# Down-projection weights issued from ScalarE's DMA queue instead of SyncE's, later in the visit in front

## The chip, the cores and the metric

The kernel runs on one core of a Trainium2 chip. The metric is the device time of one execution in microseconds (us). Before the change it is 2698.66 us, the median of three runs (2696.80 to 2702.49).

## The reference

One step of a one-layer encoder trunk over 576 tokens (512 of a prompt and 64 of a running stream), with width 2048. A projection feeds four mixers (SSD, HGRN2, forgetting attention, RG-LRU); their outputs go through `w_out` and are added to x. Then comes the part in which the change lies, a gated feed-forward with width 5632:

```
h2 = rms(x, ln2)
x  = x + (silu(h2 @ w_gate) * (h2 @ w_up)) @ w_down
```

All weights and activations are float32. The kernel splits each operand of a product into a high part (rounded to the engine's fp32r format) and a low part (the rest), and adds three products: high by high, high by low, low by high.

## The kernel before, in words

**Visits.** The feed-forward is a row of 82 units or visits, u = 0 to 81. The first 44 (UG) compute gate and up columns; the last 38 are the down projection, called t = u - 44 = 0 to 37 here. Each visit multiplies two by two blocks by a Strassen-like scheme with seven products, at positions 0 to 6. TensorE does all products in one long row, `product(s)`, with s counting products. Each product is a chain of matmuls [128 x 128] by [128 x 288], three for each pair of rows.

**Pairs.** The 22 pairs of rows of the gated result are written to `glu_spill` in HBM and come back as `dx_hi` and `dx_lo` (1 MB each, so 2 MB for a pair) into six slots. A down visit works on the pairs that are in the slots then, a window given by the list FIRST:

```
FIRST = (0, 0, 1, 2, 4, 6, 9, 10, 11, 12, 13, 15, 18, 19, 20, 21, 22, 24, 30, 30, 30, 30)
```

Pair m is used in visits FIRST[m] to FIRST[m] + 7. So the number of pairs in the visits t = 0 to 37 is 2 3 4 4 5 5 6 6, 4 4 4 5 5 6 5 6, 6 5 5 5 5 5 6 5, 6 6 5 4 3 2 5 5, 4 4 4 4 4 4. A product has three matmuls for each pair. There are eight accumulators, one for each block of 256 output columns, and the visits go round them: in t = 0 to 7 ScalarE copies the sums from PSUM into `acc` (`first_visit`), and from t = 8 on VectorE adds to them.

**Pair loads.** Pairs 0 to 5 are loaded around visit 43 and 44. Pair m from 6 on goes into the slot of pair m - 6 and is loaded by SyncE (`load_pair`, line 647) when the visit FIRST[m - 6] + 7 has ended, that is, at the start of the visit behind it: t = 8 (two pairs), 9, 10, 12, 14, 17, 18, 19, 20, 21, 23, 26, 27, 28 and 29.

**Weights.** The weights of a visit lie in `f_raw`, two buffers used in turn. A down visit loads 2 halves of 128 KB for each of its pairs (line 617), that is 256 to 768 KB for a half, in rows of 1 KB. ScalarE makes the high parts (`f_hi`, `hi_of`), VectorE the low parts (`f_lo`, `lo_of`). Four of the seven products need sums of weights, which VectorE makes (`combine`, into `s_buf` or back into `f_raw`).

**Order of the work.** Every engine runs its own list in order, with semaphores between them. ScalarE in step s makes `f_hi` of product s + 2, which waits until product s - 1 has ended; then it evacuates PSUM. VectorE in step s first adds the sums of product s - 1 that are due, then makes the `combine` that is due, then `f_lo` of product s + 2. At positions 3, 4 and 5 of a visit the `combine` is that of the next visit, and the first of them waits for the next visit's weights (`f_raw` loaded, line 2185). Product s on TensorE waits for its `f_lo`.

**SyncE's list.** For each u: `next_unit(u)` waits until the low part of the last product of visit u is made (`lo_by_dve`) and then loads the weights of visit u + 2, into the same buffer; then come the spills of the gated result, the pair loads that are due and `x_back`, a block of the residual (`load_x`). All are in one queue, in this order.

Of the kernel before, what the change touches and what calls it, by code (L numbers as in the profile page):

```python
# [12 lines left out]
P = 128  # L13
# [42 lines left out]
def column_of(kind, n, part):  # L56
    return {"B": W_B + n * P, "C": W_C + n * P, "x0": W_X + 2 * n * P, "x1": W_X + (2 * n + 1) * P,
            "z0": W_Z + 2 * n * P, "z1": W_Z + (2 * n + 1) * P,
            "q": W_BQ + n * P, "f": W_BF + n * P, "i": W_BI + n * P, "g": W_BG + n * P,
            "cq": W_CQ + n * P, "ck": W_CK + n * P, "cv": W_CV + n * P, "cg": W_CG + n * P,  # L60
            "dx": W_DX + n * P, "dg": W_DG + n * P}[part]
# [84 lines left out]
UG = FF // P  # L146
UD = KT // 2
FIRST = (0, 0, 1, 2, 4, 6, 9, 10, 11, 12, 13, 15, 18, 19, 20, 21, 22, 24, 30, 30, 30, 30)
SLOTS = 6
U_ALL = UG + FIRST[-1] + UD  # L150
# [17 lines left out]
def order_of(u):  # L168
    return IN_UNIT1 if u == 1 else IN_FIRST if u < UG else IN_SECOND


def start_of(u):

    return 7 * u + (u > 0)


def at_step(s):

    if s < 8:
        return 0, s  # L180
    u, i = divmod(s - 1, 7)
    return u, order_of(u)[i] if u < U_ALL else 0


def step_of(u, p):
    return start_of(u) + order_of(u).index(p)


def split(s):

    return s - 3
# [11 lines left out]
def window_of(u):  # L203

    t = u - UG
    inside = [m for m, f in enumerate(FIRST) if f <= t < f + UD]
    return inside[0], inside[-1] + 1
# [54 lines left out]
def hybrid_layer(nc, a, o):  # L262
# [4 lines left out]
    with ctx:  # L267
# [10 lines left out]
        def at(offset, name, shape, dt=F32):  # L278

            with ExitStack() as stack:  # L280
                if offset:
                    stack.enter_context(nc.sbuf_tensor(f"below_{name}", [P, offset // 4], F32))
                return stack.enter_context(nc.sbuf_tensor(name, shape, dt))
# [78 lines left out]
        f_raw = [at(i * 178176, f"f_raw{i}", [P, 32 * P]) for i in range(2)]  # L362
# [128 lines left out]
        S = {}  # L491
# [48 lines left out]
        def _(sp):  # L540
# [22 lines left out]
            for c, (t_0, n) in enumerate(CHUNKS):  # L563
                src = a["x_prompt"][0, t_0:t_0 + n, :] if c < 4 else a["x_sample"][0]
# [4 lines left out]
            for n, (kind, unit, pt, u) in enumerate(BLOCKS):  # L569
                if n >= 2:  # L570
                    sp.wait_ge(S["lo_done"], 2 * n - 2)
                dst = raw[n % 2][:, :].rearrange("p (k c) -> p k c", c=P)
# [4 lines left out]
                else:  # L577
                    c0 = column_of(kind, unit, pt)
# [24 lines left out]
            w_gate = a["w_gate"][0].rearrange("(k p) c -> p k c", p=P)  # L603
            w_up = a["w_up"][0].rearrange("(k p) c -> p k c", p=P)

            def load_unit(u):
                loaded = S[f"f_raw{u % 2}_loaded"]
                if u < UG:
                    dst = f_raw[u % 2][:, :].rearrange("p (k i c) -> p k i c", i=2, c=P)
                    for i, w in enumerate((w_gate, w_up)):  # L610
                        sp.dma_start(dst[:, :, i, :], w[:, :, u * P:(u + 1) * P]).then_inc(loaded, 16)
                else:
                    (j0, j1), c0 = window_of(u), (u - UG) % UD * 2 * P
                    dst = f_raw[u % 2][:, 0:4 * (j1 - j0) * P].rearrange("p (h j c) -> p h j c", h=2, c=2 * P)
                    src = a["w_down"][0][2 * j0 * P:2 * j1 * P, c0:c0 + 2 * P].rearrange("(j h p) c -> h p j c", h=2, p=P)
                    for h in range(2):
                        sp.dma_start(dst[:, h], src[h]).then_inc(loaded, 16)

            def next_unit(u):

                sp.wait_ge(S["lo_by_dve"], split(step_of(u, 6)) if u else 4)
                if u + 2 < U_ALL:
                    load_unit(u + 2)

            def spill_x(n):
# [41 lines left out]
            load_w_out(N1 + 3)  # L667
            sp.wait_ge(S["norm_lo"], KT)
            load_unit(0)
            for n in range(N1 + 4, N1 + N2):  # L670
                load_w_out(n)
                spill_x(n - N1 - 4)
            for n in range(N2 - 4, len(WOUT_SUMS)):
                spill_x(n)
            sp.wait_ge(S["half_used"], 2 * (N1 + N2))
            load_unit(1)
            for u in range(U_ALL):
                if u == UG - 1:
# [496 lines left out]
        def _(act):  # L1175
# [329 lines left out]
            for task, after in zip(ORDER, ORDER[1:] + [("end",)]):  # L1505
                if task[0] == "half":
                    _, n, h = task
# [10 lines left out]
                else:  # L1518
                    _, kind, n, s, u = task
# [32 lines left out]
            def hi_of(s):  # L1552

                u, p = at_step(s)
                if s >= PRODUCTS:
                    return
                if p in (1, 2, 3, 4):
                    act.wait_ge(S["s_made"], 4 * u - 4 + {1: 2, 2: 1, 3: 3, 4: 4}[p])
                else:
                    act.wait_ge(S[f"f_raw{u % 2}_loaded"], 32 * (u // 2 + 1))  # L1560
                act.wait_ge(S["f_used"], {8: 5, 9: 7, 10: 6}.get(s, s - 2))
                own.tell(fn(tiles(f_hi[slot_of(s)], u), source(u, p), ACT.Copy), "f_hi_done")

            def x_hi(k, halves=(0, 1)):

                src = input_of(k)
                for b in halves:
                    act.wait_ge(S["x_made"], 8 * k + 4 * b + 4 if k < 4 else (37, 33, 35, 39)[k - 4] + b)
                    if k == 0:
                        act.wait_ge(S["lo_done"], 2 * (N1 + N2))  # L1570
                    elif k == 1:
                        act.wait_ge(S["half_used"], 2 * (N1 + N2))
                    elif k > 3:
                        act.wait_ge(S["x_made"], 38 if k == 4 else 36 if k < 7 else 39 + b)
                        act.wait_ge(S["in_lo"], 8)
                    if k == 5:
                        act.wait_ge(S["f_used"], 6)
                    elif k == 7:
                        act.wait_ge(S["in_lo"], 10)
                    own.tell(fn(part_at(HI_AT[k])[:, 4 * b:4 * b + 4, :], src[:, 4 * b:4 * b + 4, :], ACT.Copy), "in_hi")  # L1580

            def glu_hi_of(j):

                act.wait_ge(S["t_made"], 4 * j + 4)
                if j > 0:
                    act.wait_ge(S["glu_spilled"], 32 * j)
                own.tell(fn(glu_hi[:, :, :], glu_t[:, 1:8, :], ACT.Copy), "in_hi")

            def evacuate_unit(u, p):

                if p == 0:
                    act.wait_ge(S["f_used"], step_of(u, 0) + 1)
                    if u > 1:
                        act.wait_ge(S["u_evac"], evac(u - 1) + 1)
                    own.tell(fn(p1_sb[:, :], psum_of(u, X), ACT.Copy), "banks_copied")
                elif p == 5:
                    act.wait_ge(S["f_used"], step_of(u, 5) + 1)
                    if u >= 2:
                        act.wait_ge(S["glu_spilled"], 32 * (u // 2))
                    fn(glu(u, 0), psum_of(u, X), ACT.Silu)  # L1600
                if p == (4 if u == 1 else 5):
                    act.wait_ge(S["u_evac"], evac(u) + 4)
                    own.tell(fn(glu(u, 1), glu(u, 1), ACT.Silu), "x_taken")

            def first_visit(u, p):

                dst = acc[u - UG]
                if p in (0, 3, 5, 6):
                    act.wait_ge(S["f_used"], step_of(u, p) + 1)
                    if p == 0:  # L1610
                        copied = fn(dst[:, 4, :], psum_of(u, X), ACT.Copy)
                    elif p == 3:
                        copied = fn(dst[:, 3:6:2, :], psum_two(u, Z), ACT.Copy)
                    elif p == 5:
                        copied = fn(dst[:, 0, :], psum_of(u, X), ACT.Copy)
                    else:
                        copied = fn(dst[:, 1:3, :], psum_two(u, Z), ACT.Copy)
                    own.tell(copied, "banks_copied")
# [45 lines left out]
            hi_of(9)  # L1664
            x_hi(4)

            for s in range(8, PRODUCTS):
                if s == 9:

                    evacuate_unit(1, 0)  # L1670
                hi_of(s + 2)
                if s in (8, 9, 10):
                    x_hi(s - 3)
                if s > 9:
                    u, p = at_step(s - 1)
                    if u < UG:
                        evacuate_unit(u, p)
                    elif u < UG + UD:
                        first_visit(u, p)
                u, i = divmod(s - 1, 7)  # L1680
                if i == 1 and u % 2 == 0 and u <= UG:
                    glu_hi_of(u // 2 - 1)
                if s - 1 in OUT_AT:
                    out_copy(*OUT_AT[s - 1])
# [15 lines left out]
        def _(dve):  # L1700
# [438 lines left out]
            for task in ORDER:  # L2139
                if task[0] == "stage":  # L2140
                    _, kind, n, s, u = task
                    mixers[kind](n, s, u)
# [298 lines left out]
```

## Time and profile before

| | |
|---|---|
| median of three runs | 2698.66 us |
| profiled execution | 2696.0 us |
| its span | 2694.3 us |
| granted TensorE clock, mean | 0.994 |
| TensorE busy (PE) | 2630.0 us, 98% |
| weight loads into TensorE (PEld) | 2566.3 us, 95% |
| VectorE (DVE) | 1690.9 us, 63% |
| ScalarE (ACT) | 1107.3 us, 41% |
| GpSimd (POOL) | 361.7 us, 13% |

The span is the time from the first to the last instruction in the profile; the execution's own time is 1.7 us longer. Busy time is the share in which an engine runs instructions; registers, semaphores and DMA issues are not counted. The down projection takes the time from about 2166 us to the end. SPq and ACTq are the DMA queues that SyncE and ScalarE issue to. In a row of the timeline the first two numbers are start and duration in us, and brackets give the idle time in front of the instruction and what ended it. "To landing" is the time from the issue of a DMA until its last byte has been counted.

### The profile page before, as it was taken

The numbers are of one execution on the slowest core, as the hardware profiler recorded it, in microseconds if no ns is written. First come the engines' busy times: TensorE is split into PE (matmuls) and PEld (weight loads), VectorE is DVE, ScalarE is ACT, GpSimd is POOL, SyncE is SP. The second block draws the span as 40 slices with busy tenths as digits, with TensorE's granted clock in tenths as the row PEclk, the third lists the DMA queues.
The fourth block names the chain that finished last, engine by engine and source line by source line (L and its number), as shares of the span: only waits on it lengthen the run. The fifth ranks groups of instructions, "written<-read, shape, count | busy, mean of one in ns | idle before, by whom it ended". The sixth has DMA issues, their size and how long they took to land.

```text
span 2694.3 us, 45642 instructions
## 1 busy us (share of the span) xinstructions
PE 2630.0 (98%) x19315; PEld 2566.3 (95%) x19315; DVE 1690.9 (63%) x2319; ACT 1107.3 (41%) x1533; POOL 361.7 (13%) x167
## 2 busy tenths in 40 slices
PE   8999999999999999999999999999999989999998
PEld 8999999998888999989999999999999989999998
DVE  5835444421122653388777777777777766888787
ACT  5334555444334632254444444343434344333333
POOL 3443222222222333300000000000000000000000
PEclk9999999999999999999999999999999999999999
DMA  7322222222222364224444444444444474656443
GB/s 228 81 68 78 69 74 71 71 78 60 66 59 72 117 185 121 81 70 141 140 140 141 140 140 140 141 140 141 140 141 141 142 272 147 237 189 224 165 167 106
DMA packets 417333, 345.05 MB, mean 128 GB/s; under 512 B 15424, under 2 KB 395564, under 8 KB 416556
## 3 DMA queue, kind: packets, MB, share of 16 engines
q1 hardware_dynamic: 400500, 328.83, 40.3%
q10 hardware_dynamic: 16632, 13.31, 1.6%
q8 instruction: 154, 2.52, 0.4%
q14 instruction: 47, 0.39, 0.0%
HBM read 275.54 MB, written 66.58 MB: 127 GB/s over the span
## 4 chain that ended last, share of the span: by engine, by line
PE 53%; DVE 2%; DMA 1%; issue 1%; ACT 0%; SPq 0%; DVEq 0%; ACTq 0%
PE pair L761 53%; DMA f_raw<-in_w_down_dram 1%; DVE f_lo L1705 0%; DVE gx_hi L1705 0%; DVE s_buf L1705 0%; PE pair L1161 0%; DVE xq L1713 0%; DVE gx_th L1705 0%; DMA out_dram<-y_tok 0%; DVE xq L1705 0%; DVE glu_t L1705 0%; ACT f_hi L1179 0%; DVE acc L1705 0%; DVE glu_lo L1705 0%; DVE f_raw L1705 0%
## 5 line engine op out<-in xcount | busy, mean ns | idle before, releaser
L761 PE MATMUL pair<-gx_lo,f_hi 128*128 128x288 f32 x2520 | 545.2, 298 | 8.4 <-ACT pre L1179 4.4
L761 PE MATMUL pair<-gx_hi,f_hi 128*128 128x288 f32 x2424 | 520.3, 295 | 0.0
L1179 ACT ACTIVATE f_hi<-f_raw 128x1024 fp32r<-128x1024 f32 (+5 forms) x328 | 292.9, 894 | 531.8 <-PE pair L761 526.5
L761 PE MATMUL pair<-h_hi,w_hi 128*128 128x288 f32 x2208 | 489.2, 301 | 7.2 <-DVE h_lo L1705 2.7
L761 PE MATMUL pair<-h_hi,w_lo 128*128 128x288 f32 x2208 | 478.7, 296 | 0.0
L761 PE MATMUL pair<-h_lo,w_hi 128*128 128x288 f32 x2208 | 478.5, 296 | 0.0
L713 POOL TENSOR_TENSOR w_lo<-raw,w_hi 128x1024 fp32r<-128x1024 f32 x138 | 343.4, 2491 | 774.1 <-ACT w_hi L1179 773.4
L761 PEld LDWEIGHTS pair<-gx_lo,f_hi 128*128 128x128 f32 x2520 | 418.1, 189 | 9.0 <-ACT pre L1179 4.7
L761 PE MATMUL pair<-gx_lo,f_lo 128*128 128x288 f32 x1424 | 421.2, 296 | 0.0
L761 PEld LDWEIGHTS pair<-gx_hi,f_hi 128*128 128x128 f32 x2424 | 398.6, 188 | 0.0
L761 PE MATMUL pair<-dx_hi,f_hi 128*128 128x288 f32 x1232 | 367.7, 298 | 14.0 <-DVE f_lo L1705 9.1
L761 PEld LDWEIGHTS pair<-h_hi,w_hi 128*128 128x128 f32 x2208 | 357.5, 189 | 12.7 <-issue 7.7
L761 PE MATMUL pair<-dx_lo,f_hi 128*128 128x288 f32 x1232 | 365.2, 296 | 0.0
L761 PE MATMUL pair<-dx_hi,f_lo 128*128 128x288 f32 x1232 | 364.9, 296 | 0.0
L1705 DVE TENSOR_TENSOR f_lo<-f_raw,f_hi 128x1024 fp32r<-128x1024 f32 (+5 forms) x328 | 331.4, 1011 | 52.0 <-ACT f_hi L1179 51.8
L761 PEld LDWEIGHTS pair<-h_hi,w_lo 128*128 128x128 f32 x2208 | 358.2, 189 | 0.0
L761 PEld LDWEIGHTS pair<-h_lo,w_hi 128*128 128x128 f32 x2208 | 357.9, 189 | 0.1
L1179 ACT ACTIVATE f_hi<-s_buf 128x1024 fp32r<-128x1024 f32 (+5 forms) x243 | 216.7, 892 | 341.2 <-PE pair L761 334.6
L1705 DVE TENSOR_TENSOR f_lo<-s_buf,f_hi 128x1024 fp32r<-128x1024 f32 (+5 forms) x243 | 245.9, 1012 | 132.6 <-ACT f_hi L1179 131.3
L761 PE MATMUL pair<-gx_hi,f_lo 128*128 128x288 f32 x1048 | 308.1, 294 | 0.0
L761 PEld LDWEIGHTS pair<-gx_lo,f_lo 128*128 128x128 f32 x1424 | 270.6, 190 | 0.0
L761 PEld LDWEIGHTS pair<-dx_hi,f_hi 128*128 128x128 f32 x1232 | 233.4, 189 | 17.0 <-ACT acc L1179 7.0
(226 smaller groups left out, 2985.8 us busy)
## 6 DMA issues: line engine op xcount, KB each, us to landing
raw<-in_w_in_dram SPq DMA_DIRECT2D x52, 1024.0 KB, 5.7
f_raw<-in_w_gate_dram SPq DMA_DIRECT2D x44, 1024.0 KB, 5.7
f_raw<-in_w_up_dram SPq DMA_DIRECT2D x44, 1024.0 KB, 9.4
glu_spill<-glu_hi SPq DMA_DIRECT2D x22, 1008.0 KB, 3.8
glu_spill<-glu_lo SPq DMA_DIRECT2D x22, 1008.0 KB, 3.8
dx_hi<-glu_spill SPq DMA_DIRECT2D x22, 1008.0 KB, 7.1
dx_lo<-glu_spill SPq DMA_DIRECT2D x22, 1008.0 KB, 9.1
f_raw<-in_w_down_dram SPq DMA_DIRECT2D x28, 640.0 KB, 6.4
```

The source lines that it names most:

```text
L713: pool.tensor_tensor(lo, src, hi.bitcast(F32), ALU.subtract).then_inc(S["lo_done"], 1)
L761: return nc.tensor.matmul(out, lhsT, rhs, start=start, stop=stop, **kw)
L1179: return nc.scalar.activation(out, in_, f, **kw)
L1705: return V.tensor_tensor(out, x, y, op)
```

## The change

SyncE's list keeps the loads of gate and up weights and loses those of the down weights, with their waits. `next_unit(u)` now waits and loads only while u + 2 < 44. ScalarE gets `load_down(u)`, with the same wait (the count of low parts), the same two DMAs and the same semaphore. It is called in the step of the first product of the visit in front, behind that step's `f_hi` and the evacuation. Pair loads, spills and `x_back` stay in SyncE's queue.

```diff
             def load_unit(u):
-                loaded = S[f"f_raw{u % 2}_loaded"]
-                if u < UG:
-                    dst = f_raw[u % 2][:, :].rearrange("p (k i c) -> p k i c", i=2, c=P)
-                    for i, w in enumerate((w_gate, w_up)):
-                        sp.dma_start(dst[:, :, i, :], w[:, :, u * P:(u + 1) * P]).then_inc(loaded, 16)
-                else:
-                    (j0, j1), c0 = window_of(u), (u - UG) % UD * 2 * P
-                    dst = f_raw[u % 2][:, 0:4 * (j1 - j0) * P].rearrange("p (h j c) -> p h j c", h=2, c=2 * P)
-                    src = a["w_down"][0][2 * j0 * P:2 * j1 * P, c0:c0 + 2 * P].rearrange("(j h p) c -> h p j c", h=2, p=P)
-                    for h in range(2):
-                        sp.dma_start(dst[:, h], src[h]).then_inc(loaded, 16)
+                dst = f_raw[u % 2][:, :].rearrange("p (k i c) -> p k i c", i=2, c=P)
+                for i, w in enumerate((w_gate, w_up)):
+                    sp.dma_start(dst[:, :, i, :], w[:, :, u * P:(u + 1) * P]).then_inc(S[f"f_raw{u % 2}_loaded"], 16)
 
             def next_unit(u):
 
-                sp.wait_ge(S["lo_by_dve"], split(step_of(u, 6)) if u else 4)
-                if u + 2 < U_ALL:
+                if u + 2 < UG:
+                    sp.wait_ge(S["lo_by_dve"], split(step_of(u, 6)) if u else 4)
                     load_unit(u + 2)
 
...
+            def load_down(u):
+
+                act.wait_ge(S["lo_by_dve"], split(step_of(u - 2, 6)))
+                (j0, j1), c0 = window_of(u), (u - UG) % UD * 2 * P
+                dst = f_raw[u % 2][:, 0:4 * (j1 - j0) * P].rearrange("p (h j c) -> p h j c", h=2, c=2 * P)
+                src = a["w_down"][0][2 * j0 * P:2 * j1 * P, c0:c0 + 2 * P].rearrange("(j h p) c -> h p j c", h=2, p=P)
+                for h in range(2):
+                    act.dma_start(dst[:, h], src[h]).then_inc(S[f"f_raw{u % 2}_loaded"], 16)
+
             for s in range(8, PRODUCTS):
...
                 u, i = divmod(s - 1, 7)
+                if i == 0 and UG <= u + 1 < U_ALL:
+                    load_down(u + 1)
                 if i == 1 and u % 2 == 0 and u <= UG:
                     glu_hi_of(u // 2 - 1)
```

## Rows read from the trace of the kernel before

**Rows 1.** Busy us by window: PE, PEld, DVE, ACT, POOL, clock, DMA share, GB/s.

```profile
2140.00:2180.00 40.00, 35.67 (x250) 34.68 (x249) 24.06 (x39) 15.99 (x27) 0.00 (x0) 0.96 0.73 287
...
2205.00:2564.00 359.00, 358.86 (x2707) 358.42 (x2706) 281.35 (x372) 141.34 (x199) 0.00 (x0) 1.00 0.56 189
...
2540.00:2580.00 40.00, 35.21 (x260) 34.81 (x259) 29.28 (x53) 14.13 (x26) 0.00 (x0) 0.98 0.69 249
```

**Rows 2.** Waits of SyncE's queue, 2110 to 2694 us: total, times, longest.

```profile
SPq L617 <- DVE f_lo L1705: 390.1, 38, 15.7
```

**Rows 3.** Timeline of SyncE's queue around the start of visit t = 18.

```profile
2412.73 0.95 SPq L617 DMA_DIRECT2D f_raw<-in_w_down_dram  x2
2416.48 0.34 SPq L647 DMA_DIRECT2D dx_hi<-glu_spill  x1
```

**Rows 4.** Timeline of ScalarE in visit t = 18.

```profile
2416.54 0.74 ACT L1179 ACTIVATE f_hi<-s_buf 128x640 fp32r<-128x640 f32 x1 [1.28 <-PE pair L761]
...
2426.49 0.74 ACT L1179 ACTIVATE f_hi<-f_raw 128x640 fp32r<-128x640 f32 x1 [1.26 <-PE pair L761]
```

**Rows 5.** Timeline of VectorE in visit t = 18: the next visit's first sum.

```profile
2422.03 0.82 DVE L1705 TENSOR_TENSOR s_buf<-f_raw 128x640 f32<-128x640 f32 x1
```

**Rows 6.** Timeline of ScalarE in a visit of four pairs, t = 27.

```profile
2550.00 0.63 ACT L1179 ACTIVATE f_hi<-s_buf 128x512 fp32r<-128x512 f32 x1 [1.38 <-PE pair L761]
...
2557.95 0.52 ACT L1179 ACTIVATE f_hi<-f_raw 128x384 fp32r<-128x384 f32 x1 [0.97 <-PE pair L761]
```

**Rows 7.** Timeline of VectorE and TensorE where a load came late, t = 2.

```profile
2197.88 0.69 DVE L1705 TENSOR_TENSOR s_buf<-f_raw 128x512 f32<-128x512 f32 x1 [5.00 <-DMA f_raw<-in_w_down_dram]
...
2199.33 0.37 PE L761 MATMUL pair<-dx_hi,f_hi 128*128 128x288 f32 x1 [3.16 <-DVE f_lo L1705]
```

**Rows 8.** DMA issues: second halves of weight loads; us to landing comes last.

```profile
f_raw<-in_w_down_dram SPq DMA_DIRECT2D x1, 640.0 KB, 7.0
...
f_raw<-in_w_down_dram SPq DMA_DIRECT2D x1, 768.0 KB, 7.5
...
f_raw<-in_w_down_dram SPq DMA_DIRECT2D x1, 512.0 KB, 5.2
...
f_raw<-in_w_down_dram SPq DMA_DIRECT2D x1, 256.0 KB, 3.3
```

**Rows 9.** DMA issues of the two pairs at 2276.75, 2277.13 and 2277.61 us.

```profile
dx_hi<-glu_spill SPq DMA_DIRECT2D x1, 1008.0 KB, 4.6
...
dx_lo<-glu_spill SPq DMA_DIRECT2D x1, 1008.0 KB, 6.7
...
dx_hi<-glu_spill SPq DMA_DIRECT2D x1, 1008.0 KB, 8.7
```

**Rows 10.** Timeline of both queues: a weight load and a store, near 2619 us.

```profile
2618.67 0.92 SPq L617 DMA_DIRECT2D f_raw<-in_w_down_dram  x2
...
2619.47 0.36 ACTq L1633 DMA_DIRECT2D out_dram<-y_tok  x1
```

**Rows 11.** DMA issues: stores at 2615.88 us, alone, and at 2619.47 us.

```profile
out_dram<-y_tok ACTq DMA_DIRECT2D x1, 256.0 KB, 2.0
...
out_dram<-y_tok ACTq DMA_DIRECT2D x1, 256.0 KB, 6.2
```

**Rows 12.** Timeline of SyncE's queue and VectorE in visit t = 29.

```profile
2569.40 0.34 SPq L647 DMA_DIRECT2D dx_hi<-glu_spill  x1
...
2576.42 0.83 DVE L1705 TENSOR_TENSOR s_buf<-f_raw 128x640 f32<-128x640 f32 x1 [4.49 <-DMA f_raw<-in_w_down_dram]
```

**Rows 13.** Windows behind the late load of t = 2; columns as in rows 1.

```profile
2199.30:2202.00 2.70, 2.67 (x13) 2.70 (x14) 2.48 (x4) 0.00 (x0) 0.00 (x0) 0.61 0.08 14
2202.00:2204.50 2.50, 2.50 (x16) 2.50 (x15) 0.69 (x1) 0.74 (x2) 0.00 (x0) 0.74 0.85 186
```

**Rows 14.** Timeline of SyncE's queue and VectorE in visit t = 0.

```profile
2165.82 0.32 SPq L647 DMA_DIRECT2D dx_hi<-glu_spill  x1
...
2173.77 0.55 DVE L1705 TENSOR_TENSOR s_buf<-f_raw 128x384 f32<-128x384 f32 x1
```

## The prediction

> **What bounds the kernel now.** The busy shares of the page come first (PE 98%), then the busy time of the engines by stretch. The reader is to see that in the middle of the down projection, 2205 to 2564 us, TensorE is busy 358.86 of 359.00 us [rows 1]: nothing waits there, so nothing is to be gained there. TensorE stands still at the stage's two ends only: 4.33 us in 2140 to 2180 and 4.79 us in 2540 to 2580 [rows 1], where visits have few pairs and loads come late. SyncE's own waits look large (390.1 us before the weight loads, 38 times [rows 2]), but SyncE is idle by nature: that wait says how early it stands ready, not that anything is late.
>
> So the question is only how much slack a weight load has today, and what is left of it.
>
> **When the load starts.** Take the visit of five pairs (t = 18) that starts at 2416.48, when ScalarE and the pair load are both let go. Today SyncE issues its load of the next visit's weights at 2412.73 [rows 3], 3.75 us before the visit starts, for the wait is over as soon as the low part of the last product in front is made, two products ahead. The change asks for the same count, but ScalarE comes to it only behind its f_hi of the step, which waits for the end of the visit in front: it runs 0.74 us from 2416.54 [rows 4], so the load starts at 2417.28, 0.80 us after the visit's start and 4.55 us later than now. The same holds in all 38 visits (0.7 us after the start with four pairs, plus 0.63 for ScalarE's copy to acc in the first eight). The wait in ScalarE's queue costs nothing: the product that it has just waited for needed the count.
>
> **When it is needed.** VectorE's first sum of the next weights stands in its queue ahead of the f_lo of this visit's sixth product. Today it runs at 2422.03 [rows 5], 5.55 us into the visit, though the weights landed earlier. The sixth product itself starts at about 2426.43 (ScalarE's next f_hi starts 0.06 behind each product's start [rows 4]), 9.95 us into the visit; with four pairs 7.9 us (five products from 2550.00 to 2557.95 [rows 6]), with three 5.95 by the same proportion. From landing to that product it took 1.45 us where a load did come late, four pairs behind four: the sum at 2197.88, TensorE at 2199.33 [rows 7]. Each pair more in the sum or the f_lo adds 0.13 (0.82 against 0.69 us, [rows 5, 7]): 1.71 for five behind five, 1.84 for six behind five.
>
> **Alone, a load just fits.** The second half of a load is issued some 0.45 us behind the first and lands 7.0 us later with five pairs, 7.5 with six, 5.2 with four, 3.3 with two [rows 8]; so the whole takes 7.45, 7.95, 5.65 and 3.75 us, and about 4.7 with three, between its neighbours. Five behind five: 0.80 + 7.45 + 1.71 = 9.96 against 9.95. The slack is used up, no more. Late are t = 3 (five behind four, with the acc copy: 0.7 + 0.63 + 7.45 + 1.58 - 7.9 = 2.5), t = 4 (0.6), t = 5 (1.3), with about 2 us in all for a colder clock and some tenths in t = 11 and 30: 6.6 us.
>
> **But it is no longer alone.** A pair of 2 MB is let go at the start of the visit [rows 3]. Today the weights are 3.75 us ahead of it. After the change the pair is 0.8 us ahead of the weights. This happens in 15 visits: t = 8 (two pairs), 9, 10, 12, 14, 17 to 21, 23, 26 to 29. Two pairs that went out into idle queues at 2276.75 show what a pair costs: its four halves' first three landed 4.6, 7.1 and 9.6 us after the first issue (issues at 2276.75, 2277.13, 2277.61, plus [rows 9]), so 2.1 us of latency and 2.5 us for each half. Weights behind one pair land 7.1 us plus their own time without latency (3.55 for four pairs, 5.35 for five, 5.85 for six, 2.6 for three, 1.65 for two) into the visit. Bounds for this: from below, no delay by the pair at all (0.8 + the time alone); from above, one MB more in front (2.5 us in each of 15 visits, 37 us in all). I take "behind the pair", by the nearest row of two queues: a store of 256 KB on ScalarE's queue took 2.0 us alone and 6.2 us [rows 11] when it went out 0.8 us behind a weight load of SyncE's [rows 10]. ScalarE's queue was not served first.
>
> TensorE's wait in each, landing + way - start of the sixth product:
> t = 8: 12.05 + 3.55 + 1.45 - 7.9 = 9.1; t = 9: 10.65 + 1.45 - 7.9 = 4.2; t = 10 (five behind four): 12.45 + 1.58 - 7.9 = 6.1.
> t = 12, 14, 21, 23 (six behind five): 12.95 + 1.84 - 9.95 = 4.85, four times 19.4.
> t = 17 to 20 (five behind five): 12.45 + 1.71 - 9.95 = 4.2, four times 16.8.
> t = 26 (four behind five) 10.65 + 1.58 - 9.95 = 2.3; t = 27 (three behind four) 9.7 + 1.32 - 7.9 = 3.1; t = 28 (two behind three) 8.75 + 1.06 - 5.95 = 3.9.
> t = 29 waits already: visit starts at 2569.40, the weights come at 2576.42, 7.0 us in [rows 12]; then 12.45, so 5.4 more.
> Sum 70.3 us.
>
> **The clock.** After the wait of 3.16 us at 2199.33 [rows 7] the granted clock was 0.61 for 2.7 us and 0.74 for 2.5 us [rows 13], the lower of the two levels (1.2 of 2.4 GHz) for most of it: 5.2 us x (1 - 0.67) would be 1.7; counted by its 29 matmuls [rows 13] at 0.132 us (15 of them fill a product of 1.99 us in t = 18), 1.4 us were lost. VectorE is behind at that time too, so a part may be hidden; bounds 0 and 1.7. I take 1.4 in the 14 visits that stood still for the first time: 19.6 us.
>
> **The start.** Weights for t = 1 are summed at 2173.77 today; after the change they go out just behind the fourth pair (2165.82 [rows 14]) and land at 2165.82 + 7.1 + 2.6 = 2175.5, 1.8 us late, and the next two follow that shift: 2 us, between 0 and 9 (if the loads for t = 2 and 3 fall wholly behind pairs five and six).
>
> **Edits at nothing.** Two DMA issues on ScalarE, 0.95 us by SyncE's row [rows 3], 38 times: ScalarE waits 1.2 us before its next f_hi [rows 4], which covers them; uncovered they would be 36 us, and a little of that may show in visits of two or three pairs, which wait for loads anyway. SyncE's 38 waits go; the pairs were not held by them (both conditions come true at the same start), except the third pair, which needs no hurry. x_back goes out in mid visit; at worst its 0.6 MB (1.4 us) stands in front of the weights' tail in six visits, 8 us.
>
> A rule of the Trainium skill speaks against the change: DMA: Bandwidth & Descriptors, "Issuing engines are not separate DMA queues", says that DMAs of ScalarE and SyncE end on the same 16 engines and interleave, so a second issuing engine saves issue time alone. The store of [rows 11] agrees in that it gained nothing. By even interleaving, weights and pair at half speed each, t = 8 and 9 come out some 6 us better and the rest as it is; by the row's order it is the sum above.
>
> **Sum.** 70.3 + 19.6 + 6.6 + 2 = 98.5 us. The profiled execution took 2696.0 us (span 2694.3), 2.7 below the median 2698.66; it becomes about 2795, the median about 2797.
>
> **Rivals.**
> 1. The pair doesn't hold the weights up (ScalarE's queue gets its full rate at once). For it: two queues, and the weights' engine share alone is low. Against: [rows 11], and that 2 MB more are moved in those very microseconds. Then only the visits whose next has more pairs wait: t = 10 by 1.8, six behind five by 0.6 four times, t = 29 by 0.9, with 6.6 and 2 from above: 14 us, 2713.
> 2. In between: weights and pair share so that the weights land 2 us sooner and half of the clock loss is hidden by VectorE: 98.5 - 28 - 10 = 60, 2759.
> 3. Worse: weights move in rows of 1 KB (256 columns of 4 bytes), pairs in rows of 8 KB (7 x 288 values); if turns are taken row by row in the start, too, the start costs 9, x_back 8, and mixing costs some 0.7 us in each of 15 visits: 98.5 + 7 + 8 + 10 = 123, 2822.
> 4. The other side: ScalarE's queue is served ahead of SyncE's, so that the weights for t = 3, which stood behind two pairs until 2197.88, come in time, and the wait of 3.16 us with its 1.4 of clock goes: up to 4.6 us, 2694. It decides only if a load of five pairs lands within 7.4 us of its issue in all visits with a pair, and t = 3 to 5 and 10 find 1 to 2 us that no row shows.
> That the change doesn't do what it says would show as no change; the diff leaves no room for it but a wait hidden twice.
>
> **How the numbers follow.** Forecast 0.62, rival 1 0.12, rival 2 0.13, rival 3 0.08, rival 4 0.03, no change 0.02. I predict 2797. From 2735 to 2830 leaves out rival 1, 4 and no change (0.17) and a little of 3. No change is within 0.2%, 5.4 us, which is about what a measurement can tell: faster 0.03, within 0.02, slower 0.95.
>
> **What would show it.** Right: ScalarE's issues 0.8 us into each visit; VectorE's first sum waiting for f_raw's DMA in the 15 named visits, TensorE idle 4 us before the sixth product and nowhere between; the clock below 1 behind each. Wrong: f_raw landing within 8 us of the start although a pair is in flight (rival 1), or the waits there but the products not late, which would mean slack in f_lo that I have not counted.

## The result and the profile after

The change costs time: 2831.40 us median (2829.52 to 2833.33, four runs) against 2700.18 us for the kernel before in the same call, ratio 1.0487 (95% interval 1.0470 to 1.0504). The direction and the mechanism of the forecast held; the size did not. 2797 us were predicted, and 2831.4 us lie above the range's upper end of 2830.

The profiled execution has a span of 2827.3 us, 133.0 longer than before. TensorE's line of busy times and the chain of waits by engine, from the page of the kernel after:

```profile
PE 2663.9 (94%) x19315; PEld 2596.6 (92%) x19315; DVE 1690.1 (60%) x2319; ACT 1107.5 (39%) x1533; POOL 361.7 (13%) x167
...
PE 47%; DMA 8%; DVE 3%; ACT 1%; issue 0%; ACTq 0%; DVEq 0%
```

The same 19315 matmuls keep TensorE busy for 33.9 us more (2630.0 before), at a mean granted clock of 0.972 (0.994 before): that is the clock. The other 99.1 us are idle time. DMA, 1% of the chain before, is 8% of it now. Windows of the kernel after (columns as in [rows 1]): the middle from t = 3 to the end of t = 27 (the same visits as the second row there), and two stretches behind the wait in t = 12:

```profile
2218.00:2684.00 466.00, 386.86 (x2700) 383.25 (x2700) 279.79 (x370) 140.87 (x197) 0.00 (x0) 0.90 0.43 145
...
2385.30:2388.00 2.70, 2.61 (x11) 2.62 (x12) 2.70 (x5) 0.00 (x0) 0.00 (x0) 0.50 0.02 6
2388.00:2391.00 3.00, 3.00 (x14) 3.00 (x14) 2.01 (x3) 0.84 (x1) 0.00 (x0) 0.50 0.00 0
```

The middle, where TensorE had stood still for 0.14 us [rows 1], now has 79 us of idle time in 466, and the mean clock there is 0.90. Behind a wait the clock is at the lower level (0.50, so 1.2 GHz) for 5.7 us. Waits of the last stage, in the kernel after (total, times, longest):

```profile
PE pair L753 <- DVE acc L1708: 93.0, 15, 9.6
PE pair L753 <- DVE f_lo L1708: 20.2, 7, 10.7
...
DVE s_buf L1708 <- DMA f_raw<-in_w_down_dram: 148.3, 33, 10.9
```

Fifteen times TensorE waits for an acc of VectorE (its addition of a product's sums, which frees the PSUM bank), once in each of the 15 visits that a pair goes into, called pair visits here. Timeline of the kernel after, at the start of the stage and then in visit t = 18 (answers to [rows 14] and [rows 3 to 5]):

```profile
2168.63 0.32 SPq L639 DMA_DIRECT2D dx_hi<-glu_spill  x1
2168.73 0.38 ACTq L1666 DMA_DIRECT2D f_raw<-in_w_down_dram  x1
...
2185.38 0.56 DVE L1708 TENSOR_TENSOR s_buf<-f_raw 128x384 f32<-128x384 f32 x1 [8.71 <-DMA f_raw<-in_w_down_dram]
2186.42 0.58 PE L753 MATMUL pair<-dx_hi,f_hi 128*128 128x288 f32 x1 [10.73 <-DVE f_lo L1708]
...
2486.16 0.32 SPq L639 DMA_DIRECT2D dx_hi<-glu_spill  x1
2486.22 0.74 ACT L1171 ACTIVATE f_hi<-s_buf 128x640 fp32r<-128x640 f32 x1 [1.24 <-PE pair L753]
2486.25 0.96 ACTq L1666 DMA_DIRECT2D f_raw<-in_w_down_dram  x2
...
2497.93 0.83 DVE L1708 TENSOR_TENSOR s_buf<-f_raw 128x640 f32<-128x640 f32 x1 [6.14 <-DMA f_raw<-in_w_down_dram]
2498.67 0.82 DVE L1708 TENSOR_TENSOR f_lo<-s_buf,f_hi 128x640 fp32r<-128x640 f32 x1
2499.41 0.75 DVE L1708 TENSOR_TENSOR acc<-acc,pair 128x576 f32<-128x576 f32 x1
...
2500.21 0.40 PE L753 MATMUL pair<-dx_hi,f_hi 128*128 128x288 f32 x1 [4.14 <-DVE acc L1708]
```

In t = 18 the pair goes out 0.09 us ahead of the weights, the weights are there 11.77 us into the visit, and TensorE starts its sixth product 2.28 us later. What the two queues moved meanwhile (q1 is SyncE's, q10 ScalarE's; packets, MB, share of 16 engines), while the pair is under way, in two us out of that, and then behind the pair:

```profile
q1 hardware_dynamic: 263, 1.90, 77.3%
q10 hardware_dynamic: 328, 0.34, 19.5%
...
q1 hardware_dynamic: 84, 0.68, 85.4%
q10 hardware_dynamic: 80, 0.08, 14.3%
...
q1 hardware_dynamic: 6, 0.01, 0.7%
q10 hardware_dynamic: 974, 0.97, 94.3%
```

The first two rows are 2488.16 to 2494.16, the next 2491.16 to 2493.16, the last 2494.16 to 2497.16. In two us the queues move 84 and 80 packets, nearly the same count, but 0.68 and 0.08 MB: a packet of the pair is 8 KB, one of the weights 1 KB. So the pair gets 1.90 of 2.24 MB, 85%, and the weights' bulk, 0.97 MB, moves when the pair is done. The Trainium skill, DMA: Bandwidth & Descriptors, "Queues, rings and completion order", says that each DMA engine takes turns between the queues packet by packet; equal counts agree with it, though no run here shows whether what that page calls a packet is what the profile counts as one.

The visits, each measured from ScalarE's first f_hi of one to that of the next (us, before and after):

| visits | before | after | longer by |
|---|---|---|---|
| t = 0, 1, 2 | 11.62, 10.84, 16.04 | 21.03, 17.49, 11.29 | 11.3 in all |
| t = 8, 9, 10 | 11.13, 11.17, 11.42 | 23.70, 18.96, 20.31 | 12.6, 7.8, 8.9 |
| t = 12, 14 | 13.85, 13.94 | 22.62, 22.31 | 8.8, 8.4 |
| t = 17 to 20 | 13.94, 13.94, 13.88, 13.89 | 21.41, 19.85, 20.56, 22.95 | 7.5, 5.9, 6.7, 9.1 |
| t = 21, 23 | 13.85, 13.94 | 24.14, 22.11 | 10.3, 8.2 |
| t = 26 to 29 | 13.94, 11.14, 8.33, 11.87 | 19.87, 17.50, 16.17, 16.80 | 5.9, 6.4, 7.8, 4.9 |
| t = 3, 4, 5, 11, 30 | | | 1.4, -0.1, 0.6, -0.2, -0.5 |

The 15 pair visits make 119.0 us, the start 11.3. All others are within 0.5 us of before. The stretch ahead of the stage is 2.8 us longer here, and what comes behind the start of t = 37 is 1.9 us shorter; between the executions of all runs below the stretch ahead differs from before by -0.5 to 2.8 us.

### The profile page after: what moved, and what is told of

It is laid out like the page before. It is cut to its first block, busy times and chain, and to the rows that moved or that the text cites. A ratio compares the mean times of both kernels' runs of the same rounds, so it can differ in the third digit from the quotient of the medians.

```text
span 2827.3 us, 45640 instructions
## 1 busy us (share of the span) xinstructions
PE 2663.9 (94%) x19315; PEld 2596.6 (92%) x19315; DVE 1690.1 (60%) x2319; ACT 1107.5 (39%) x1533; POOL 361.7 (13%) x167
## 4 chain that ended last, share of the span: by engine, by line
PE 47%; DMA 8%; DVE 3%; ACT 1%; issue 0%; ACTq 0%; DVEq 0%
PE pair L753 46%; DMA f_raw<-in_w_down_dram 8%; DVE f_lo L1708 1%; ACT f_hi L1171 1%; DVE xq L1716 0%; DVE acc L1708 0%; DVE s_buf L1708 0%; PE pair L1153 0%; DVE gx_hi L1708 0%; DVE gx_lo L1708 0%; DVE gx_th L1708 0%; DVE xq L1708 0%; DVE gx_tl L1708 0%; ACT L1171 0%; DVE f_raw L1708 0%
## 5 line engine op out<-in xcount | busy, mean ns | idle before, releaser
L753 PE MATMUL pair<-dx_hi,f_hi 128*128 128x288 f32 x1232 | 382.8, 311 | 114.6 <-DVE acc L1708 93.0
L753 PE MATMUL pair<-dx_lo,f_hi 128*128 128x288 f32 x1232 | 377.4, 306 | 0.0
L753 PE MATMUL pair<-dx_hi,f_lo 128*128 128x288 f32 x1232 | 376.4, 306 | 0.0
L753 PEld LDWEIGHTS pair<-h_hi,w_hi 128*128 128x128 f32 x2208 | 357.5, 189 | 12.6 <-issue 7.7
L753 PEld LDWEIGHTS pair<-dx_hi,f_hi 128*128 128x128 f32 x1232 | 246.1, 200 | 120.6 <-DVE acc L1708 96.6
```

The source lines that it names most:

```text
L753: return nc.tensor.matmul(out, lhsT, rhs, start=start, stop=stop, **kw)
```

## The experiments

Each run is given with its ratio to the kernel before in the same call and the 95% interval.

**1. The same load times from SyncE's queue.** The weights go back into SyncE's queue, at the end of its turn, behind the pair that is due at the visit's start (and in t = 9, 17 and 20 behind x_back). The main lines of the edit; `load_down` moves into SyncE's list:

```diff
+                sp.wait_ge(S["f_used"], start_of(u - 1))
...
+                    sp.dma_start(dst[:, h], src[h]).then_inc(S[f"f_raw{u % 2}_loaded"], 16)
...
+                if u != UG - 1 and UG <= u + 2 < U_ALL:
+                    load_down(u + 2)
...
-                    act.dma_start(dst[:, h], src[h]).then_inc(S[f"f_raw{u % 2}_loaded"], 16)
...
-                if i == 0 and UG <= u + 1 < U_ALL:
-                    load_down(u + 1)
```

> The down weights go back into SyncE's queue, but are issued at the time of the changed kernel: behind the pairs due at the start of the visit. Theory (the time of the issue and the 2 MB pair in front of it cost the time, the queue doesn't): about as slow as the changed kernel, 2820 to 2850 us, and VectorE's first sum waits for f_raw in the same 15 visits. Rival (ScalarE's queue is itself slow, or is served last): the time of the kernel before, 2700 us, or at most the 15 us that the later issue alone would cost.

Measured 2826.43 us (2825.33 to 2827.54), 1.0476 (1.0455 to 1.0497). Timeline of SyncE's queue and TensorE in its t = 18:

```profile
2481.83 0.34 SPq L649 DMA_DIRECT2D dx_hi<-glu_spill  x1
...
2482.74 1.24 SPq L625 DMA_DIRECT2D f_raw<-in_w_down_dram  x2
...
2496.47 0.61 PE L766 MATMUL pair<-dx_hi,f_hi 128*128 128x288 f32 x1 [4.73 <-DVE acc L1710]
```

One queue, where the weights must stand behind the pair, loses the same: 4.73 us of wait here, 90.2 us in all. So the late issue costs the time, and the other queue does not give it back.

**2. ScalarE's queue, but early.** The load is issued behind the sixth product, one visit sooner.

```diff
-                if i == 0 and UG <= u + 1 < U_ALL:
-                    load_down(u + 1)
+                if i == 5 and UG <= u + 2 < U_ALL:
+                    load_down(u + 2)
```

> The down weights stay in ScalarE's queue, but their call stands at the sixth product of the visit two in front, where SyncE's wait used to come true, some 4 us before the visit in front starts. Theory: the time of the kernel before, 2695 to 2706 us, no wait for f_raw in t = 4 to 28. Rival (ScalarE's queue is slow or served last): still 2760 us or more.

Measured 2705.48 us (2701.53 to 2708.34), 1.0025 (1.0014 to 1.0036): 125.9 us of the loss are gone. What stays in the visits sits in t = 9 (7.8 us longer than before) and t = 29 (3.2); the start, t = 0 to 2, takes 38.4 us (38.5 before). Timeline in t = 9: weights, pair, VectorE's first sum, first in the kernel before, then in this one:

```profile
2285.09 0.38 SPq L617 DMA_DIRECT2D f_raw<-in_w_down_dram  x1
...
2287.88 0.34 SPq L647 DMA_DIRECT2D dx_hi<-glu_spill  x1
...
2293.24 0.69 DVE L1705 TENSOR_TENSOR s_buf<-f_raw 128x512 f32<-128x512 f32 x1 [0.77 <-DMA f_raw<-in_w_down_dram]
```
```profile
2287.16 0.37 ACTq L1666 DMA_DIRECT2D f_raw<-in_w_down_dram  x1
...
2289.95 0.32 SPq L639 DMA_DIRECT2D dx_hi<-glu_spill  x1
...
2301.41 0.69 DVE L1708 TENSOR_TENSOR s_buf<-f_raw 128x512 f32<-128x512 f32 x1 [6.88 <-DMA f_raw<-in_w_down_dram]
```

The lead over the pair is 2.8 us in both, and in both the two pairs of t = 8 are still under way when the weights are issued, but the weights come 8.2 us after their issue from the one queue and 14.2 us from the two. DMA queues of experiment 2, 2290 to 2296 and 2296 to 2300 us:

```profile
q10 hardware_dynamic: 1036, 1.03, 55.9%
q1 hardware_dynamic: 131, 0.93, 39.1%
...
q1 hardware_dynamic: 366, 1.62, 98.4%
q10 hardware_dynamic: 12, 0.01, 0.9%
```

By 2296 us 1.03 MB of 1.05 (two halves of 512 KB) had come; then 12 packets of the weights in 4 us, while the pair moved 1.62 MB. VectorE waits for the last of them.

**3. Pairs later.** The changed kernel, with pairs 6 to 21 let go two products later.

```diff
-                    sp.wait_ge(S["f_used"], start_of(UG + FIRST[m - SLOTS] + UD))
+                    sp.wait_ge(S["f_used"], start_of(UG + FIRST[m - SLOTS] + UD) + 2)
```

> The changed kernel, but pairs 6 to 21 are let go two products later (3 to 4 us into the visit), so the weights are in front of the pair. Theory (most of the cost is the collision): 2720 to 2755 us; waits of under 2 us are left in the 15 visits, the start of the stage (t = 0 to 3, 13 us) stays. Rival (the later issue alone is the cost): 2800 us or more.

Measured 2735.19 us (2735.06 to 2735.31), 1.0138 (1.0118 to 1.0158): 96 us come back. Timeline in its t = 18:

```profile
2448.06 0.95 ACTq L1666 DMA_DIRECT2D f_raw<-in_w_down_dram  x2
...
2451.94 0.32 SPq L639 DMA_DIRECT2D dx_hi<-glu_spill  x1
2455.99 0.83 DVE L1708 TENSOR_TENSOR s_buf<-f_raw 128x640 f32<-128x640 f32 x1 [2.39 <-DMA f_raw<-in_w_down_dram]
...
2458.27 0.40 PE L753 MATMUL pair<-dx_hi,f_hi 128*128 128x288 f32 x1 [0.41 <-DVE acc L1708]
```

The weights have a lead of 3.9 us and land 8.0 us into the visit instead of 11.8. What remains is t = 9 and 10 (9.7 and 4.4 us longer than before; in t = 9 the two pairs of t = 8 are still under way), t = 29 (4.3), 1.0 to 1.2 us in each of t = 12, 14, 21 and 23, and the start.

**4. x_back last.** In the changed kernel SyncE waits for the weights in flight before it issues x_back.

```diff
             def load_x(n):
...
+                u = UG + (9 if n == 0 else X_ADDED[n - 1] + (X_ADDED[n - 1] in (16, 19))) + 1
+                sp.wait_ge(S[f"f_raw{u % 2}_loaded"], 32 * (u // 2 + 1))
```

> The changed kernel, but each x_back (0.6 MB) waits until the weights in flight have landed. Theory: it stands in front of the weights' tail in eight visits with a pair (t = 9, 10, 12, 14, 17, 20, 21, 23), at up to 1.4 us each: 8 to 11 us faster than the changed kernel, 2820 to 2824 us, and weights landing 12 to 13 us into those visits. Rival (x_back costs nothing, as the prediction took it): no change, 2831 us.

Measured 2818.76 us (2815.39 to 2821.37), 1.0451 (1.0434 to 1.0469). TensorE's waits in its last stage:

```profile
PE pair L755 <- DVE acc L1710: 81.2, 15, 9.6
```

93.0 became 81.2: x_back cost 11.8 us of waits, more than the upper bound of 8 in the prediction.

**5. Sums later in the changed kernel.** VectorE makes the next visit's sums one product later, behind f_lo.

```diff
-                if i in (3, 4, 5):
+                if u < UG and i in (3, 4, 5):
...
+                if u >= UG and i in (4, 5, 6) and u + 1 < U_ALL:
+                    combine(u + 1, i - 4)
```

> The changed kernel, but in the last stage VectorE makes the next visit's sums one product later (behind products 4, 5, 6 in place of 3, 4, 5) and behind f_lo. Theory: TensorE's sixth product waits for a PSUM bank that VectorE copies out only behind the late sum and f_lo; one product later is worth 2.0 us of wait in a visit of five places, f_lo out of the way 0.8 us more, so 2.8 x 15 visits = 42 us, some 5 us at the start and 0 to 20 us of clock with the shorter waits: 2764 to 2784 us. Rival: the late weights are needed by the next product just the same, the wait only moves on: 2815 us or more.

Measured 2758.82 us (2756.93 to 2762.41), 1.0227 (1.0212 to 1.0243): 72.6 us faster than the changed kernel, somewhat beyond the theory. TensorE's busy times and its waits:

```profile
PE 2647.0 (96%) x19315; PEld 2578.4 (94%) x19315; DVE 1691.3 (61%) x2319; ACT 1105.0 (40%) x1533; POOL 361.4 (13%) x167
```
```profile
PE pair L753 <- DVE f_lo L1708: 58.8, 25, 14.1
```

The wait for acc is gone; what waits is f_lo, one product later. Idle time fell by 55.2 us (163.4 to 2755.2 - 2647.0 = 108.2), busy time by 16.9, with a mean granted clock of 0.985 against 0.972: the clock term shrinks with the waits.

**6. Sums later in the kernel before.** The same edit there.

> The kernel before with the same later sums. Theory: before, four loads land late (VectorE waits 12.6 us for them, TensorE 9.1 us for f_lo in seven places and 4.8 us for one acc); with 2.8 us more room most of the 4.8 us and half of the 9.1 us go: 3 to 8 us faster, 2691 to 2696 us. Rival: the sums so late hold up the first product of the next visit, 37 visits by 0.2 us or more: 2706 us or slower.

Measured 2693.54 us (2690.10 to 2697.11, 11 runs) against 2699.68, 0.9978 (0.9969 to 0.9987): faster than both kernels. TensorE's waits for f_lo, and the longest of them, in t = 29:

```profile
PE pair L761 <- DVE f_lo L1705: 9.9, 10, 2.7
...
2573.77 0.37 PE L761 MATMUL pair<-dx_hi,f_hi 128*128 128x288 f32 x1 [2.72 <-DVE f_lo L1705]
```

The f_lo total, 9.1 before, hides a shift. In t = 0 to 2 these waits fell from 8.7 to 5.0 us, and the three visits took 34.7 us instead of 38.5: that half of the reason held. In t = 29 the wait of 4.8 us for acc is gone, but 2.7 us for f_lo came in its place, and t = 29 and 30 together took 27.1 us instead of 26.6; t = 31 to 36 grew by 3.0. So the other half brought nothing.

**7. TensorE kept busy, too long.** Products that nobody reads fill the wait ahead of the sixth product in the 15 pair visits.

```diff
+                    if p == 4 and u - UG in FILL:
+                        name, value = read_of(u - 1, 4)
+                        pe.wait_ge(S[name], value)
+                        for _ in range(FILL[u - UG]):
+                            mm(psum_of(u - 1, W)[:, 0:P], ident[:, :], ident[:, :])
```

> The changed kernel, with products that nobody reads (28 matmuls of 128 x 128 columns at least, as many as fill the wait, 18 to 80) put ahead of TensorE's sixth product in the 15 visits that a pair goes into, so that TensorE is not idle while the weights are late. Theory: beyond the waits themselves (83 us) these visits lose 36 us because the granted clock is 0.50 for 5 to 6 us behind each wait; with TensorE kept busy the clock stays up and 20 to 33 us come back: 2798 to 2812 us. Rival: the 36 us are further waits and not the clock: 2827 to 2838 us.

Measured 2859.12 us (2857.44 to 2861.31), 1.0596 (1.0580 to 1.0612). TensorE in its t = 12, and the window from 2220 to 2700 us (t = 3 to 27, less some 4 to 5 us at either end):

```profile
2387.68 9.54 PE L755 MATMUL pair<-ident 128*128 128x128 f32 x84
...
2220.00:2700.00 480.00, 478.23 (x3788) 477.49 (x3787) 273.35 (x359) 136.75 (x190) 0.00 (x0) 1.00 0.41 139
```

42 products gave 84 matmuls and took 9.54 us, against a wait of 5.74: the filler itself was the delay, and the run's time tells nothing of the clock. Its trace does. The clock is 1.00 where the changed kernel had 0.90, and from the start of the sixth product to the end of the visit t = 12 takes 4.29 us instead of 7.02; over all 15 pair visits it is 56.9 instead of 85.5 us. TensorE does the same products without a wait in both stretches, so the clock costs the changed kernel 28.6 us there.

**8. Experiment 2 with two pairs later.** Pairs 8 and 21 (visits t = 9 and 29) let go two products later.

```diff
-                    sp.wait_ge(S["f_used"], start_of(UG + FIRST[m - SLOTS] + UD))
+                    sp.wait_ge(S["f_used"], start_of(UG + FIRST[m - SLOTS] + UD) + (2 if m in (8, 21) else 0))
```

> Weights from ScalarE's queue, one visit early (behind the sixth product, as in the second experiment), and the two pairs of visits t = 9 and t = 29 let go two products later. In the second experiment these two pairs went out 2.8 and 2.0 us behind the weights, from the other queue, and the weights landed 14.2 and 11.9 us after their issue (8.1 and 9.0 us in the kernel before at the same lead, where one queue holds both); where the lead was 4.3 us nothing was late. Theory: with a lead over 4 us the 7.8 and 3.7 us go: 2691 to 2697 us. Rival: ScalarE's queue itself costs the 6 us, or the pairs then come late: 2702 us or more.

Measured 2702.62 us (2699.89 to 2704.68), 1.0013 (1.0004 to 1.0022): in the rival's range and not in the theory's. Both named visits got short again (t = 9 11.17 us, t = 29 10.11, against 19.00 and 15.03 in experiment 2), but t = 10 took 21.10 us instead of 11.39. Timeline there:

```profile
2297.88 0.37 ACTq L1666 DMA_DIRECT2D f_raw<-in_w_down_dram  x1
...
2300.30 0.32 SPq L639 DMA_DIRECT2D dx_hi<-glu_spill  x1
...
2313.73 0.82 DVE L1708 TENSOR_TENSOR s_buf<-f_raw 128x640 f32<-128x640 f32 x1 [7.55 <-DMA f_raw<-in_w_down_dram]
```

The next visit now has the short lead, 2.4 us, and its weights need 15.9 us; the edit moved the loss on. The rival's reason, a slow queue, does not fit t = 9, where with a lead of 6.0 us the weights took 8.3 us. But the lead alone does not decide either. In experiment 3 the leads of t = 8, 9 and 10 were 3.05, 3.07 and 3.09 us, and the weights took 5.6, 13.9 and 8.5 us; only in t = 9 earlier pairs were still under way when they were issued, as is the pair of t = 9 here.

**9. Half the filler.** 21 in place of 42 products in t = 12, and so on.

> The seventh experiment with half as many products that nobody reads (9 to 40 of 128 x 128 x 128 in the same 15 visits). There one of them took 0.227 us in place of the 0.11 reckoned, so that they ran on behind the weights' landing (9.5 us in visit t = 12, where the wait had been 5.7 us); half of them, 2 to 9 us, end just inside the waits. Theory: the 36 us that the pair visits lose beyond their waits are the granted clock of 0.50 behind each wait, and most of it comes back: 2798 to 2812 us. Rival: they are further waits of VectorE's or ScalarE's order and not the clock: 2827 to 2838 us.

Measured 2816.16 us (2812.49 to 2819.62), 1.0431 (1.0414 to 1.0448): 15 us back, less than the theory's 19 to 33. TensorE in its t = 12, and a window behind the wait:

```profile
2380.23 4.85 PE L755 MATMUL pair<-ident 128*128 128x128 f32 x42
...
2387.63 0.40 PE L755 MATMUL pair<-dx_hi,f_hi 128*128 128x288 f32 x1 [2.55 <-DVE acc L1715]
```
```profile
2387.60:2390.00 2.40, 2.37 (x18) 2.38 (x19) 2.40 (x4) 0.03 (x1) 0.00 (x0) 1.00 0.00 0
```

The clock is 1.00 where it was 0.50. From the start of the sixth product to the end of the visit t = 12 takes 4.26 us instead of 7.02; over the 14 pair visits that still wait it is 57.7 instead of 81.1 us. So the clock is worth at least 23.4 us in these; in t = 9 and 18 it still fell (0.66 and 0.71 behind the wait), so that this is less than the 28.6 of experiment 7. The run won only 15 because the sixth product starts later in these visits, by 7.1 us in all (in t = 12 the weights land 14.69 instead of 13.18 us into the visit), and the start and the visits behind t = 29 took some 3 us more; why the weights land later is open.

**10. The start early.** In the changed kernel the weights of t = 1 and 2 alone are issued as in experiment 2.

```diff
-                if i == 0 and UG <= u + 1 < U_ALL:
+                if i == 0 and UG <= u + 1 < U_ALL and u + 1 not in (UG + 1, UG + 2):
                     load_down(u + 1)
+                if i == 5 and u + 2 in (UG + 1, UG + 2):
+                    load_down(u + 2)
```

> The changed kernel, but the weights of t = 1 and t = 2 alone are issued as early as in the kernel before (behind the sixth product two visits in front, still from ScalarE's queue); all others stay where the change put them. Theory: visits t = 0 to 2 grew by 11.3 us because these two loads stand behind pairs 3 to 5 and two spills; with them in front the 11.3 us go and the 15 pair visits stay as they are: 2818 to 2822 us, with VectorE's and TensorE's waits at 10.7 and 6.6 us there gone. Rival: the pairs and spills of the start keep the loads late whenever they are issued, or the loss is handed on to t = 2 and 3: 2828 us or more.

Measured 2816.27 us (2815.35 to 2817.20), 1.0436 (1.0419 to 1.0453). TensorE at the two places:

```profile
2174.70 0.58 PE L753 MATMUL pair<-dx_hi,f_hi 128*128 128x288 f32 x1 [1.61 <-DVE f_lo L1710]
...
2197.98 0.37 PE L753 MATMUL pair<-dx_hi,f_hi 128*128 128x288 f32 x1 [2.26 <-DVE f_lo L1710]
```

The waits of 10.73 and 6.55 us are 1.61 and 2.26. Visits t = 0 to 2 take 37.13 us instead of 49.81, and the pair visits stay within 1.1 us each. The rest of the 15 us lies ahead of the stage (2.9 us in the two profiled executions), where executions differ.

## Why the forecast was right in kind and too small

**The mechanism held.** The weights do stand behind the pair: experiment 3 takes the pair out of the way and 96 us come back, experiment 1 shows the same loss in one queue. Rival 1, that the pair doesn't hold the weights up, and rival 4, ScalarE's queue served first, are out, and with the 15% that the weights get so is even sharing. Rival 2 wanted the weights 2 us sooner than behind the pair; among the visits with one pair and no x_back t = 18 and 29 came nearest to that, at 0.7 us, and its 2759 us are 72 away. Landings were close to "behind one pair" where nothing else came in: t = 26 10.79 (10.65 forecast), t = 19 12.09 (12.45), t = 18 11.77 (12.45). Rival 3 had named the reason, turns by rows of 1 and 8 KB, and its 2822 us came nearest. It showed elsewhere than rival 3 had put it: the visits without x_back were little later (0.9 and 1.4 us in t = 27 and 28), those with it and the start were.

**The sum, term by term:**

| term | forecast | measured | from |
|---|---|---|---|
| waits in the 15 pair visits | 70.3 | 88.2 | 93.0, less 4.8 in t = 29 before |
| pair visits beyond their waits (clock) | 19.6 | 30.8 | 119.0 - 88.2; 28.6 are the clock by experiment 7 |
| start, t = 0 to 2 | 2 | 11.3 | visit lengths |
| late alone, t = 3, 4, 5, 11, 30 | 6.6 | 1.3 | visit lengths |
| sum | 98.5 | 131.6 | the span grew by 133.0 |

So the path was right and its sizes were not. Three terms failed by being too small: the waits in the pair visits by 17.9 us (x_back was put at nothing, and the way from landing to product lacked an instruction), the clock with what else stands beside it by 11.2, and the start by 9.3. Loads that are late alone were put 5.3 us too high, which hid a part.

**Edits at nothing: x_back.** The forecast took it at nothing, and at worst as 1.4 us "in six visits, 8 us". It was 11.8 us of waits (experiment 4), in eight visits. In t = 9, 17 and 20 x_back goes out 0.8 us into the visit, as before. In t = 10, 12, 14, 21 and 23 it went out 10.2 to 11.8 us in with the kernel before, behind SyncE's wait and its load of the next weights; the change took both out of SyncE's list, and now it goes out 5.8 to 6.9 us in. In t = 12, which starts at 2324.79 and 2369.85, before and after:

```profile
2336.51 0.53 SPq L653 DMA_DIRECT2D x_back<-xT_spill  x1
...
2376.70 0.37 SPq L645 DMA_DIRECT2D x_back<-xT_spill  x1
```

In all eight the weights are under way until 12 us into the visit or later. It needed a term, for the forecast itself had the weights still under way 10 us into a visit.

**The way from landing to the sixth product.** The forecast took 1.45 us and 0.13 for each pair more, from t = 2 [rows 7]. Measured 2.01 (four behind four) to 2.42 (six behind five): 0.57 us more in each of 14 visits, 7.9 us. In t = 18 TensorE waits for "DVE acc", not for f_lo: the product also needs its PSUM bank, and VectorE's acc that empties it stands behind sum and f_lo. In t = 2 ScalarE still did the copies (`first_visit`), so that the row used as a model lacked an instruction of the place it was used for. The kernel before has a row with that instruction, in t = 29, where the sum ran at 2576.42 [rows 12]:

```profile
2578.30 0.40 PE L761 MATMUL pair<-dx_hi,f_hi 128*128 128x288 f32 x1 [4.79 <-DVE acc L1705]
```

That is 1.88 us for five behind two, where the forecast's way gives 1.32. 11.8 + 7.9 is a little more than the 17.9 that were missing; other landings were somewhat earlier than forecast.

**The clock.** 1.4 us for a visit came from a wait of 3.16 us, with the granted clock at 0.61 and 0.74 behind it [rows 13]. In t = 12 it was 0.50 for 5.7 us, and the two products from the sixth on took 7.02 us against 4.29 with the clock up, so 2.7 are lost. Experiment 7 gives 28.6 / 15 = 1.9 for a visit, experiment 9 at least 23.4 / 14 = 1.7. Only 2.2 of the 30.8 us are left for all else. The loss doesn't follow the wait's length: from the sixth product's start to the end, t = 26 (wait 3.02) took 6.93 us, t = 18 (wait 4.14) 5.80, and with the filler of experiment 7 4.30 and 4.26. A bound of 1.7 from one wait was too narrow.

**The start.** The forecast let the weights of t = 1 stand behind one pair and land at 2175.5. They went out 0.10 us behind the fourth pair, the two spills of 1 MB followed at 2173.77 and 2176.70, and they landed at 2185.38, 16.65 us after their issue. Spills had no place in the sum, nor did the loads of t = 2 that then stand behind pairs 4 and 5; the forecast had the latter as its upper bound, 9, and the start came out above it, at 11.3. Experiment 10 confirms that the late issue is the cause (12.7 back); how the loss splits between the pairs and the spills is not shown.

**When the load starts.** 0.80 us into the visit, behind f_hi's end, was wrong: ScalarE's queue sends at 2486.25, 0.03 us after f_hi starts and 0.71 before it ends. The copies of the first eight visits did not hold the load up either: in t = 3 it goes out 0.05 us after f_hi starts, and TensorE waits 1.2 us where 2.5 were forecast. So loads that are late alone cost 1.3 and not 6.6 us. In the sum for a load behind a pair the time of its own issue does not occur.

## What to carry to other kernels

Before a load is moved, list every transfer that it then stands beside, with the size of its rows: two queues here moved equal counts of packets, and a load in rows of 1 KB beside one in rows of 8 KB got 15% of the bytes (no run changed the rows), and a load that was nearly done waited 5 us more for its last packets. With earlier pairs under way, one queue kept the order that a lead of 2.8 us had given and two queues lost it. Ask too what else a wait was holding back: with SyncE's wait gone, x_back went out 4 to 5 us earlier in five visits, into the weights' way. When a wait is priced after a wait elsewhere, compare what VectorE and ScalarE do in both places.

## What was not expected of the hardware

- A DMA in ScalarE's list goes out while the ACTIVATE ahead of it still runs: 2486.25, with f_hi from 2486.22 to 2486.96.
- Two busy queues got equal counts of packets and not equal bytes: 84 and 80 in 2 us, 0.68 and 0.08 MB.
- A load can be 98% there and still be 5 us from done: 1.03 of 1.05 MB by 2296 us, the sum that waits for the last at 2301.41 (experiment 2).
